# Splitting the low-part subtraction of each weight slab into two instructions on GpSimd

### What is the reference?

```python
def hybrid_layer(x, ...):                       # first block
    h = rms_norm(x, pre_w)
    proj = h @ w_in
    ...                                         # stick-breaking attention, gated delta rule
    merged = (jax.nn.sigmoid(merge_sb) * (o_sb @ w_branch_sb)
              + jax.nn.sigmoid(merge_gdn) * (o_g @ w_branch_gdn))
    y = merged @ w_out
    return x + rms_norm(y, post_w)

def second_block(x, ...):
    h = rmsnorm(x, ln_attn_pre[l])
    mix = token_mixer(h, w_in[l], ...)          # two kinds of softmax attention
    x = x + rmsnorm(mix @ w_out[l], ln_attn_post[l])
    h = rmsnorm(x, ln_mlp_pre[l])
    u = jnp.square(jax.nn.relu(h @ w_up[l]))
    x = x + rmsnorm(u @ w_down[l], ln_mlp_post[l])
    return x
```

### What does the change do?

GpSimd's subtraction of a slab, one instruction of 128x1024, becomes two of 128x512, one after the other. The signal to TensorE and to the DMA queue is given once, by the second. The wait for the high part stands once, ahead of the first.

```diff
     def split(n):
         q = n % 4
         pool.wait_ge(s.slab_hi[q], n // 4 + 1)
-        pool.tensor_tensor(m.ring[:, q, 1, :], m.raw_ring[:, q, :], m.ring[:, q, 0, :].bitcast(F32), ALU.subtract).then_inc(s.slab_lo[q], 1)
+        for half in range(2):
+            f = slice(512 * half, 512 * half + 512)
+            p = pool.tensor_tensor(m.ring[:, q, 1, f], m.raw_ring[:, q, f], m.ring[:, q, 0, f].bitcast(F32), ALU.subtract)
+        p.then_inc(s.slab_lo[q], 1)
```

### What did one profiled run look like?

The page is one execution under the profiler, slowest core; times in us unless marked ns, Lnnn a source line. Parts: engine busy times, 40 slices in busy tenths (PEclk is TensorE's granted clock), DMA queues, the critical chain, the costliest instruction groups (busy, mean ns, idle before and its releaser), DMA issues.

```text
span 1114.0 us, 15033 instructions
## 1 busy us (share of the span) xinstructions
PE 1092.2 (98%) x5749; PEld 887.7 (80%) x5749; DVE 546.7 (49%) x1155; ACT 570.8 (51%) x1086; POOL 438.2 (39%) x236
## 2 busy tenths in 40 slices
PE   8999999999999999999999999999999999999997
PEld 7877868778788788788777777789888888888886
DVE  3649789788775224143345454625111114544444
ACT  6556757667778642253456555645322224333333
POOL 4244243342533444544132323344444446444441
PEclk9999999999999999999999999999999999999999
DMA  9133121221321332723222321212333333322312
GB/s 259 42 95 86 39 62 53 76 58 38 77 76 43 94 94 96 240 60 98 76 57 58 98 87 63 77 58 78 116 104 100 95 95 122 105 95 96 98 53 76
DMA packets 140530, 97.25 MB, mean 87 GB/s; under 512 B 9013, under 2 KB 125090, under 8 KB 140458
## 3 DMA queue, kind: packets, MB, share of 16 engines
q1 hardware_dynamic: 137432, 91.89, 28.1%
q10 hardware_dynamic: 3026, 4.40, 1.2%
HBM read 94.14 MB, written 2.91 MB: 87 GB/s over the span
## 4 chain that ended last, share of the span: by engine, by line
PE 92%; DVE 3%; ACT 2%; POOL 1%; issue 1%; DMA 1%; ACTq 0%; SPq 0%; DVEq 0%
PE bank L447 30%; PE bank L1177 14%; PE bank L1159 14%; PE bank L476 6%; PE bank L832 4%; PE bank L857 4%; PE bank L841 3%; PE bank L1190 2%; PE bank L654 1%; PE bank L672 1%; PE bank L597 1%; POOL ring L2447 1%; PE bank L585 1%; PE bank L1005 1%; PE bank L967 1%
## 5 line engine op out<-in xcount | busy, mean ns | idle before, releaser
L2447 POOL TENSOR_TENSOR ring<-raw_ring,ring 128x1024 fp32r<-128x1024 f32 x160 | 391.8, 2453 | 583.2 <-ACT ring L1203 583.2
L447 PE MATMUL bank<-hT,ring 128*128 128x512 f32 x1536 | 399.4, 404 | 3.2 <-POOL ring L2447 3.2
L447 PEld LDWEIGHTS bank<-hT,ring 128*128 128x128 f32 x1536 | 277.2, 188 | 63.8 <-issue 7.7
L1203 ACT CAST ring<-raw_ring 128x1024 fp32r<-128x1024 f32 x160 | 167.4, 1048 | 112.5 <-PE bank L1177 90.3
L1177 PE MATMUL bank<-ring,ring_u 128*128 128x512 f32 x672 | 154.0, 391 | 0.0
L1159 PE MATMUL bank<-hT,ring 128*128 128x512 f32 x672 | 152.5, 389 | 0.0
L1177 PEld LDWEIGHTS bank<-ring,ring_u 128*128 128x128 f32 x672 | 126.2, 188 | 27.6
L1159 PEld LDWEIGHTS bank<-hT,ring 128*128 128x128 f32 x672 | 126.1, 188 | 26.1
L2422 DVE TENSOR_TENSOR ring_u<-u,ring_u 128x1024 fp32r<-128x1024 f32 x32 | 81.0, 2540 | 75.0 <-ACT ring_u L1784 75.0
L2427 DVE TENSOR_TENSOR u<-u 128x512 f32<-128x512 f32 x32 | 22.9, 715 | 139.2 <-ACT u L1791 139.2
L1791 ACT ACTIVATE u<-bank 128x512 f32<-128x512 f32 x32 | 19.1, 598 | 115.3 <-PE bank L1159 108.4
(11 more groups left out here) (292 smaller groups left out, 1492.2 us busy)
## 6 DMA issues: line engine op xcount, KB each, us to landing
raw_ring<-in_w_in SPq DMA_DIRECT2D x144, 256.0 KB, 3.3
raw_ring<-in_w_up SPq DMA_DIRECT2D x64, 256.0 KB, 3.2
raw_ring<-in_w_down SPq DMA_DIRECT2D x64, 256.0 KB, 2.8
raw_ring<-in_w_out SPq DMA_DIRECT2D x32, 256.0 KB, 2.8
x<-in_x SPq DMA_DIRECT2D x4, 512.0 KB, 5.7
raw_ring<-in_w_branch_sb SPq DMA_DIRECT2D x8, 256.0 KB, 3.0
raw_ring<-in_w_branch_gdn SPq DMA_DIRECT2D x8, 256.0 KB, 3.3
x<-in_x ACTq DMA_DIRECT2D x4, 512.0 KB, 6.7
```

Of the source, the lines that this page charges most:

```text
L447: p = pe.matmul(bank, m.slab_k8(n % 4)[:, a, k, :], m.hT[:, b, k, :], start=term == 0, stop=term == 23)
L1203: act.copy(m.ring[:, q, 0, :], m.raw_ring[:, q, :]).then_inc(s.slab_hi[q], 1)
L2447: pool.tensor_tensor(m.ring[:, q, 1, :], m.raw_ring[:, q, :], m.ring[:, q, 0, :].bitcast(F32), ALU.subtract).then_inc(s.slab_lo[q], 1)
```

### How fast was the old version?

| what | value |
|---|---|
| median of 3 runs | 1114.96 us |
| the profiled execution, its own time | 1115.34 us |
| its span | 1114.0 us |
| TensorE matmul busy | 1092.2 us (98%) |
| VectorE busy | 546.7 us (49%) |
| ScalarE busy | 570.8 us (51%) |
| GpSimd busy, 236 instructions | 438.2 us (39%) |
| chain that ended last: TensorE, VectorE, GpSimd | 92%, 3%, 1% |

### What happened to the run time?

New time over old: 1.0023, so close to no change.

The changed kernel takes 1117.41 us (median of 9 runs, 1116.74 to 1117.85), the kernel before 1114.96 us in as many. The ratio is 1.0023, 95% interval 1.0014 to 1.0031: 2.45 us slower, small but clear of zero.

The account below looks back on a forecast made before the run. The prediction took TensorE to bound the kernel; +1.2 us (longer waits), +0.5 us (just-in-time subtractions) and -1.2 us (VectorE held less) gave about +0.5 us: 1115.4 us, range 1112.0 to 1117.6 us.

Parts of the forecast that it names:

- no change: Whole kernel: time stays within 0.2% (2.2 us) of the kernel before; chance 0.58, against faster 0.22 and slower 0.20.
- TensorE sets the time, GpSimd's throughput does not count: Whole kernel: TensorE's matmuls are busy 1092.2 of 1114.0 us; GpSimd idles 583.2 us before its subtractions, room for 160 more instructions.
- The fixed price of a second instruction: GpSimd's subtraction of each slab: 0.1 to 0.2 us more on top of 2.45 us, 16 to 32 us of GpSimd time.
- Six waits for GpSimd: TensorE's six waits for a low part, 4.5 us in all: each grows by 0.2 us, 1.2 us lost.
- VectorE is held about 1.2 us less per meeting: VectorE instructions meeting a slab's subtraction get in between the halves, each held about 1.2 us less; 1.2 us won in all.
- A few subtractions that come just in time: GpSimd subtractions that now land just in time for TensorE: may add 0.5 us.
- The strongest other way: Delta rule and attention: held VectorE instructions on the chain, seven heads and groups, 5 us off, about 1110 us; faster: chance 0.22.

### Why was the prediction right, and where it was not?

The forecast was no change, 1115.4 us in a range of 1112.0 to 1117.6 us. The kernel took 1117.41 us, near the top of the range, 2.45 us over the kernel before and, at 0.22%, just past the 0.2% that "no change" allowed. The range held; the sum under it, +0.5 us, did not, and the reasons are a wait sized at half and a gain that was not there.

**Main cause.** TensorE waits for the end of a few subtractions, and a few more have a GpSimd step of TensorE's path queued behind them. Halving makes these end 0.14 us later, and 0.3 to 0.6 us later where a VectorE instruction slips between the halves. With only 13 of the 160 slabs in halves the kernel took 1117.01 us; with those 13 whole and the other 147 in halves it took 1115.13 us, against 1114.89 us for the kernel before.

**TensorE sets the time, GpSimd's throughput does not count: right.** GpSimd became 52 us busier (438.2 to 490.0 us) for 2.45 us; 147 of the extra instructions together are worth 0.24 us, within the noise.

**The fixed price of a second instruction, estimated at 0.1 to 0.2 us: right.** A pair that nobody disturbs takes 2.53 us in place of 2.40. (The 0.19 us that it was taken from is not GpSimd's smallest instruction, as the prediction had it; memsets of 128x1 take 0.10 us.) Over all slabs the forecast was 16 to 32 us of GpSimd time. It became 52 us: 22 us are the fixed price, and most of the rest is 27 pairs of the last stage that VectorE lengthens by 1.0 us each, where TensorE waits for none of them.

**Six waits for GpSimd grow by up to 0.2 us each, 1.2 us in all: too small by half.** They grew from 4.5 to 6.9 us, by 2.4 us. The missing part is the other side of the gain that was forecast. When VectorE comes in between the halves, the second half is held by it: at the three slabs where an attention head ends, the pair took 3.32 to 3.33 us in place of 2.73 to 2.75, and TensorE's wait went from about 0.63 to 1.21 us.

**VectorE is held about 1.2 us less per meeting, and 1.2 us of that reaches the end: right for one instruction, wrong for the engine.** The multiply took 1.79 us in place of 2.89, and the instruction behind it 1.75 in place of 2.88, but GpSimd's longer pairs then held the two after that, 1.77 us in place of 0.68 each. At the third head these four VectorE instructions in a row began 1.15 us later than before and ended 1.12 us later: nothing was won. TensorE's two waits for VectorE did fall from 2.6 to 1.4 us, by just the 1.2 us of the forecast, and that is luck: VectorE was not done sooner, TensorE came 0.6 us later to each of the two, having waited for GpSimd. These waits hide the loss of the first two heads (TensorE fell 0.58 and 0.61 us behind and was back within some 5 us). At the third head no such wait follows, and 0.55 us stayed.

**A few subtractions that come just in time add 0.5 us: right in kind, low.** They are no waits for a slab but GpSimd's other work queued behind one: a mask of the delta rule at three heads, which starts that much later and so lets a VectorE multiply end that much later (TensorE's weight loads waited 1.0 us for what hangs on it, 0.5 before) and a reciprocal root at two norms (0.4 us, no such row before), 0.9 us together. This term was to be had before the run, by reading what stands behind each subtraction in GpSimd's own order.

The measured terms, 2.4 and 0.9 us less the 1.2 us of shorter waits, make +2.1 us; in the changed kernel's profiled execution TensorE's distance to the kernel before grew by 2.06 us from 25 us to the end.

**The strongest other way, 5 us faster because held VectorE instructions sit on the path: did not happen.** Of TensorE's waits for VectorE in attention and the delta rule only those two fell, for the reason just told; the largest others stayed as they were (1.4 us for one, 0.4 us for another). Where VectorE did win time, 32.6 us on the last stage's subtraction, TensorE was not waiting for it.

**The clock is no part of the cause.** In the changed kernel's profiled execution TensorE's clock was at 1.2 GHz for part of the stretch from 9 to 13 us, worth at most 0.4 us. With the thirteen slabs whole the clock fell there too, and with only the thirteen halved it did not fall and the loss was there. The runs' mean granted clocks say the same: at 0.998 the kernel before took 1114.29 to 1115.34 us (seven runs) and the changed kernel 1117.33 to 1117.85 us (five runs).

What stays open: why nine DMA issues of ScalarE ahead of the output projection took from 5.35 to 6.30 us over five traces. That alone set these executions some 0.9 us apart; the shortest and the longest both belong to kernels with that slab in halves, so it does not go with the change.

### What carries over to other kernels?

Cutting an instruction in two lets another engine in earlier, but the second half then ends later, and so does whatever that engine meets next: here what one VectorE instruction gained by it, the ones behind it lost. Before sizing such a change, list the instructions of the cut engine whose end releases the bottleneck, and what stands behind them in that engine's own queue: here 13 of 160 carried nearly the whole effect, 2.12 of 2.45 us. A fixed price of 0.14 us was nothing as a sum over busy time and counted at those few places. And a wait that gets shorter is no proof that the engine waited for got faster: compare when that engine's instruction ends.

### What did the runs show of the hardware that was not expected?

A VectorE instruction that comes in between two GpSimd instructions holds the second for less than its own length: the 128x512 multiply, 0.68 us alone, lengthened GpSimd's second half from 1.29 to 1.73 us, by 0.44 us, at the slab at 286 us. The 128x1024 subtraction of the last stage, 1.48 us as recorded, some 0.4 us of it spent waiting for the first half's end, lengthened it from 1.29 to 2.29 us, by 1.0 us.

A waiting VectorE instruction gets its turn at the boundary of two back-to-back GpSimd instructions, even where nothing else keeps the second waiting: in the last stage VectorE's group fell from 2540 to 1512 ns each while GpSimd's pairs grew from 2.41 to 3.54 us.
